# One kernel on eight cores: weight loads of the long-window programs queued one behind another's landing

## The edit

In the two long programs SyncE waits for a load to land before it issues the next, from the loads of `w_ukv` at the end of the projections to the first two of `w_out` (512 KB each, but for `w_uq_nope` of 768 KB and `w_uq_pe` of 384 KB). The order of the loads and their buffers stay. The two programs of 128 and 256 tokens stay as they are.

```diff
--- before.py
+++ after.py
@@ -446,11 +446,18 @@
                 sp.dma_start(k.norm2_rows[HALF[b]], io["norm2_rows"][b:b + 1].to_broadcast([C, T])).then_inc(mask_ld, 16)
             sp.dma_start(k.x_own, io["x_own"]).then_inc(up_ld, 16)
 
+        def gate_alone(n):
+
+            gate_load(n)
+            sp.wait_ge(gate_ld[n // 2], 16 * (n % 2 + 1))
+
         def up_loads():
 
             sp.wait_ge(KV_done, GR)
             sp.dma_start(w_uqn, io["w_uq_nope"]).then_inc(up_ld, 16)
             sp.wait_ge(RV_done, GR)
+            if not light:
+                sp.wait_ge(up_ld, 16)
             sp.dma_start(w_uqp, io["w_uq_pe"]).then_inc(up_ld, 16)
             sp.wait_ge(mla_dve, MLA_DVE["kpe"])
             for i in range(1, PAIRS):
@@ -537,37 +544,45 @@
 
         def rest_of_heavy():
 
-            gate_load(4)
-            gate_load(5)
+            sp.wait_ge(ukv_ld, 32)
+            gate_alone(4)
+            gate_alone(5)
             sp.wait_ge(at_ready, RT)
-            gate_load(2)
-            gate_load(3)
+            gate_alone(2)
+            gate_alone(3)
             sp.wait_ge(mla_pe, MLA_PE["down_sums"])
-            gate_load(6)
-            gate_load(7)
+            gate_alone(6)
+            gate_alone(7)
             up_loads()
+            sp.wait_ge(up_ld, 32)
             sp.wait_ge(bB_done, GR)
-            gate_load(KT)
-            gate_load(KT + 1)
+            gate_alone(KT)
+            gate_alone(KT + 1)
             sp.wait_ge(gate_done, 2)
-            gate_load(KT + 4)
-            gate_load(KT + 5)
+            gate_alone(KT + 4)
+            gate_alone(KT + 5)
             sp.wait_ge(mla_pe, MLA_PE["qpe_up"])
-            gate_load(KT + 2)
-            gate_load(KT + 3)
+            gate_alone(KT + 2)
+            gate_alone(KT + 3)
             sp.wait_ge(gate_done, 4)
-            gate_load(KT + 6)
-            gate_load(KT + 7)
+            gate_alone(KT + 6)
+            gate_alone(KT + 7)
             sp.wait_ge(gate_done, 6)
             branch_load(w_b, "mla_w_o", 0, w_b_ld)
+            sp.wait_ge(w_b_ld, 16)
             branch_load(w_b, "mla_w_o", 1, w_b_ld)
+            sp.wait_ge(w_b_ld, 32)
             sp.wait_ge(x_done, 4 * GR)
             token_loads()
             sp.wait_ge(level_ready, GR * NLV)
+            sp.wait_ge(mask_ld, 48)
             branch_load(w_a, "rw_w_o", 0, w_a_ld)
+            sp.wait_ge(w_a_ld, 16)
             branch_load(w_a, "rw_w_o", 1, w_a_ld)
             sp.wait_ge(v_done, TT)
+            sp.wait_ge(w_a_ld, 32)
             out_load(2)
+            sp.wait_ge(w_out_ld[1], 16)
             out_load(3)
             sp.wait_ge(gate_done, 8)
             branch_load(w_b, "mla_w_o", 2, w_b_ld)
@@ -598,6 +613,8 @@
 
         sp.wait_ge(tile_done, NT)
         sp.dma_start(w_ukv[:, 0], io["w_ukv"][:, 0]).then_inc(ukv_ld, 16)
+        if not light:
+            sp.wait_ge(ukv_ld, 16)
         sp.dma_start(w_ukv[:, 1], io["w_ukv"][:, 1]).then_inc(ukv_ld, 16)
         if light:
             rest_of_light()
```

## What the kernel has to compute

```python
def reference(...):
    xn = rms_norm(x, norm1_w)
    p = xn @ w_in                       # streams of both mixers and both gates
    p_rw, q_down, kv_down, k_pe_raw, g_a, g_b = jnp.split(p, offs, axis=-1)
    y_a = rwkv7_branch(p_rw, ...)       # token shift, LoRAs, delta-rule scan, 8 heads of 64
    y_b = mla_branch(q_down, kv_down, k_pe_raw, ...)   # low-rank q / kv, rope, causal softmax
    mixed = jax.nn.sigmoid(g_a) * y_a + jax.nn.sigmoid(g_b) * y_b
    h = x + mixed @ w_out
    return h + peer_ffn(rms_norm(h, norm2_w), ...)     # 8 heads, top 16 of 128 x 128 experts
```

## Baseline

| what | value |
|---|---|
| median of 3 runs | 454.49 us (447.0 to 457.28) |
| the profiled execution's own time | 454.39 us |
| its span, slowest core (core 4) | 453.0 us |
| spans of cores 0, 2, 6 | 443.0, 437.5, 435.8 us |
| granted TensorE clock, core 4 | 0.870 of full speed |
| PE busy | 349.6 us (77%) |
| DVE busy | 300.8 us (66%) |
| chain that ended last | PE 38%, DMA 28%, DVE 20%, issue 6% |
| hardware queue (weights) | 43.37 MB |
| instruction queue | 0.52 MB |

### Profiler output for the unedited kernel

How to read it: one execution, slowest core, us unless ns; L and a number is a source line. 1 busy time by engine, 2 the same in 40 slices (tenths; PEclk the granted TensorE clock), 3 DMA queues, 4 the chain that set the end, 5 groups by cost and what they waited for, 6 DMA issues and landing times.

```text
span 453.0 us, 9394 instructions; the slowest of 8 cores (419.9 to 453.0 us)
## 1 busy us (share of the span) xinstructions
PE 349.6 (77%) x3826; PEld 165.8 (37%) x3826; DVE 300.8 (66%) x657; ACT 150.1 (33%) x330; POOL 125.4 (28%) x144
## 2 busy tenths in 40 slices
PE   6998978989789879888998978406766667667573
PEld 2445533448656645544664534101111101111100
DVE  2688868986694578545545259999985555556553
ACT  4479696443456745521222122311110000000001
POOL 2890000001149442000000017703774433340000
PEclk9999999998899989997899998956995665666869
DMA  6917533509134161784269918999999999999992
GB/s 218 314 49 211 179 122 94 127 13 313 64 84 137 49 199 41 210 276 145 95 195 381 317 40 294 366 389 386 386 397 412 401 401 405 398 402 416 399 417 93
DMA packets 23172, 111.40 MB, mean 246 GB/s; under 512 B 2768, under 2 KB 3152, under 8 KB 15184
## 3 DMA queue, kind: packets, MB, share of 16 engines
q0 software_dynamic: 9504, 67.11, 37.7%
q1 hardware_dynamic: 13200, 43.37, 30.2%
q10 hardware_dynamic: 416, 0.23, 0.2%
HBM read 110.24 MB, written 0.26 MB: 244 GB/s over the span
## 4 chain that ended last, share of the span: by engine, by line
PE 38%; DMA 28%; DVE 20%; issue 6%; ACT 4%; POOL 1%; SPq 1%; DVEq 0%; ACTq 0%
DMA arena<-in_peer_uv_dram,arena 25%; PE ps L775 4%; PE ps L634 4%; DMA consts<-in_consts_dram 2%; PE ps L755 2%; PE ps L1935 2%; PE ps L922 2%; PE ps L912 2%; PE ps L843 2%; PE ps L899 2%; DVE arena L1419 2%; PE ps L1115 2%; PE ps L1148 2%; PE ps L764 2%; PE ps L652 2%
## 5 line engine op out<-in xcount | busy, mean ns | idle before, releaser
L1935 PE MATMUL ps<-arena 128*64 128x512 f32 x256 | 95.6, 838 | 61.9 <-DVE arena L2070 61.9
L2077 DVE CUSTOM_DVE_ANT_0 arena<-arena 128x1024 f32<-128x1024 f32 x64 | 78.5, 1226 | 46.8 <-DMA arena<-in_peer_uv_dram,arena 46.6
L2102 POOL DMA_INDIRECT arena<-in_peer_uv_dram,arena x62 | 65.1, 1050 | 160.4 <-DVE arena L2016 97.2
L1935 PEld LDWEIGHTS ps<-arena 128*64 128x64 f32 x256 | 18.2, 169 | 139.2 <-issue 139.2
L1787 POOL TENSOR_TENSOR arena<-arena,consts 128x512 f32<-128x512 f32 x20 | 26.1, 1320 | 105.9 <-PE ps L683 74.2
L1978 ACT ACTIVATE arena<-arena 128x1 f32<-128x1 f32 x64 | 13.0, 203 | 128.1 <-DVE arena L2077 128.1
L634 PE MATMUL ps<-arena 128*128 128x65 f16 (+2 forms) x408 | 50.1, 281 | 5.2 <-DVE arena L1419 5.2
L634 PEld LDWEIGHTS ps<-arena 128*128 128x128 f16 (+1 forms) x408 | 25.8, 98 | 32.1 <-issue 7.9
L1419 DVE SCALAR_TENSOR_TENSOR arena<-arena 128x1024 f16<-128x1024 f32 (+1 forms) x18 | 21.6, 1200 | 9.7 <-ACT arena L1168 9.7
L775 PE MATMUL ps<-arena 64*64 64x64 f32 x1152 | 23.3, 226 | 5.8 <-issue 5.8
L775 PEld LDWEIGHTS ps<-arena 64*64 64x64 f32 x1152 | 20.0, 138 | 20.9 <-issue 16.6
(11 more groups left out here) (334 smaller groups left out, 555.4 us busy)
## 6 DMA issues: line engine op xcount, KB each, us to landing
arena<-in_w_in_dram SPq DMA_DIRECT2D x18, 512.0 KB, 4.8
arena<-in_w_gate_dram SPq DMA_DIRECT2D x16, 512.0 KB, 7.0
arena<-in_w_q_dram SPq DMA_DIRECT2D x16, 512.0 KB, 11.0
arena<-in_w_out_dram SPq DMA_DIRECT2D x8, 512.0 KB, 5.1
arena<-in_xT_dram SPq DMA_DIRECT2D x4, 512.0 KB, 6.4
arena<-in_mla_w_o_dram SPq DMA_DIRECT2D x4, 512.0 KB, 6.4
arena<-in_rw_w_o_dram SPq DMA_DIRECT2D x4, 512.0 KB, 8.6
arena<-in_peer_uv_dram,arena POOLq DMA_INDIRECT x66, 35.1
```

Source lines behind the costliest of these rows:

```text
L1935: last = pe.matmul(ps[HALF[b], 5 + b], weights[:, j % 4], rows[s][:, D + b * T:D + (b + 1) * T], start=False, stop=j == PICKS - 1)
L2077: dve.tensor_tensor_reduce(junk, rows[s][:, 0:D], xrep, 1.0, 0.0, ALU.mult, ALU.add, dots[:, j:j + 1]).then_inc(dot_done, 1)
L2102: pool.indirect_dma_start(rows[s], None, io["peer_uv"], bass.IndirectOffsetOnAxis(ap=index[:, j:j + 1], axis=0)).then_inc(row_ld[s], 16)
```

## On the chip

New time over old: 1.0205, so slower.

The kernel after the change takes 460.02 us (median of 4 runs, 457.25 to 467.11) against 452.23 us (median of 4, 447.0 to 457.28). The ratio is 1.0205, with a 95% interval from 1.0145 to 1.0265: slower by about 2%. In some executions the cores of one die run longer than the other's at a lower granted clock, whatever the kernel; ratios and median spans are taken from the executions without that (3 of these 4), so they differ a little from the ratio of the medians of all runs.

What follows compares the result with a forecast made beforehand. The prediction took TensorE to bound the trunk from 101 to 260 us, with DMA-bound expert gathers behind passing changes on almost whole. Minus 4.5, plus 3, plus 1 us gave 453 us, range 445 to 461.

Steps and rivals of the forecast that it cites:

- the sum: Whole kernel: minus 4.5 us for TensorE's pauses, plus 3 at the query product, plus 1 for the mask.
- the stop: At the query product, TensorE, taking its work in order, stands about 3 us for the late query weights.
- eight loads at 4.2 us: Two key-weight and six gate loads, one at a time from 101.05 us, end at about 135.
- arrival at 144 to 145 us: The two query loads need 9 to 10 us more after about 135; the query product ran at 141.5.
- The pauses: TensorE's 6.6 us without a releaser in the trunk, read as code behind queued weights; 4 to 5 us should go.
- The mask, 0 to 2 us: Attention mask, needed near 200 us, lands close to its use and may cost 0 to 2 us.
- The rival that the prediction named: Loads take 5 us or more, pauses stay; TensorE loses 10 us at query product, 3 at mask: 466 us, slower chance 0.13.

## Review

### Why the prediction was wrong

The prediction was 453 us (445 to 461), within 2% and leaning to faster; the kernel takes 460.02 us, slower by 2.05% (1.45% to 2.65%). That the number lies in the range is luck, since two steps behind it were wrong.

**The main cause.** Each load now waits for the landing of the one ahead, and the query weights stand behind six gate loads, whose own products all come after the query product. A chain of ten loads takes 44 us on the 384-token cores (96.6 to 140.5 us). TensorE waited 12.9 us for the last of them on core 6, then ran the product in 5.35 us for 2.89 at a granted clock of 0.50; the mask came 7.5 us late as well. The first expert gather moved from 232.7 to 259.8 us and the core's span from 435.8 to 458.9. With the change in the 384-token program alone the kernel was slower by 1.5% (0.8% to 2.2%) with core 2 or 6 the slowest each time. With the early loads alone one at a time (key weights, six gate loads, query weights) it was slower by 0.7% (0.2% to 1.3%); with the two query loads then moved ahead of four of the gate loads it was 1.2% faster than before (0.1% to 2.3%, three runs against three, on another chip).

**The step that failed first: the sum was worked for the 512-token program only.** The prediction asked when the query weights land "in the long program". The 384-token program shares every line of the diff and reaches its query product at 128.4 us for 141.5, 13 us earlier, while its loads start only 6 us earlier (95.3 for 101.05). One at a time they land 12 us behind the product's old start on core 6 (140.5 for 128.4) and 1.5 us behind it on core 4 (143.0 for 141.5). The margin that might have hidden this was 453.0 against 437.5 us in the one trace at hand; over ten runs it was 447.1 against 436.7, about 10 us, and the change took 15 to 20.

**A second step failed, on the 512-token cores: the low clock behind the stop was put at nothing.** The prediction had eight loads at 4.2 us, which is what core 4 shows (33.5 us for eight), and arrival at 144 to 145 us for 143. The stop, put at 3 us, was 4.5 us on core 4 and 4.7 on core 0. Behind it 24 matmuls took 4.98 and 5.35 us for 2.89, and from 142 to 154 us the granted clock of core 4 was 0.57 where it had been 1.00. From the start of the query product to the next gate product the same matmuls took 11.7 and 12.1 us for 6.9, so the clock cost about 5 us, more than the stop did. With the change in the 512-token program alone, its two cores end 4 us later and the kernel is slower by 1.0% (0.3% to 1.7%).

**The pauses: rightly read, and wrongly credited.** The prediction read TensorE's pauses without a releaser as code that arrives late, and took back 4 to 5 us from them. The traces bear out the reading. The core's instruction queue moves blocks of 16 KB, and on core 4 before the change the pauses of 2.09, 3.06 and 1.46 us end at 115.4, 163.6 and 190.9 us, where such a block ends at 113.8, 162.3 and 189.6. Over the seven traces (before, the change and five variants of it), on cores 0, 2, 4 and 6, from 100 to 240 us, each of the 87 pauses of 0.5 us or more ends 1.2 to 1.6 us behind the end of a block. But one load in flight does not remove them. Added up from 100 to 240 us, their sum fell from 8.6 to 3.6 us on core 4 and stayed on core 0 (5.2 and 5.3). On 512-token cores whose early loads went out in bursts (six cores traced) it is 2.9 to 10.1 us, 6.6 on average; with these loads one at a time (eight) it is 2.6 to 7.9, 4.8 on average. That is about 2 us fewer where 4 to 5 were counted on, and one pause of 3.06 us stands there with one load in flight. Nor could what is gained ahead of the query product be set against the stop: the weights land at 143 us all the same, and TensorE, there 2.9 us earlier on core 4 (138.6 for 141.5), only waited longer. Why a block comes late when it does is not shown.

**The mask, 0 to 2 us: right for the 512-token cores.** On core 4 VectorE's idle time ahead of it was 1.64 us for 1.31; on core 6 the mask was 7.5 us late. With only the late loads one at a time (from the second half of the gate weights to the first output weights) the mask was 8.0 us late on core 6, yet the kernel was 1.1% faster than before (0.6% to 1.6%), as that core had 10 us to spare. Where this gain comes from was not found.

**The rival that the prediction named** had the right kind, late query weights and mask with 10 and 3 us lost, and was given for the wrong program: on core 6 TensorE stood 12.9 and 6.5 us. Its 466 us takes the loss from the core that was last already, and adds 13 us to the forecast of 453; added to the median of 454.49 they give 467.5, and the sum's own minus 0.5 gives 454.0.

**The price of a load.** One load of 512 KB at a time took 3.4 to 5.4 us from issue to landing on core 6 (eight loads from 96.6 to 133.1 us), 4.8 in the middle, and 3.6 to 4.9 on core 4. The Trainium skill, page "DMA: Bandwidth & Descriptors", section "Anatomy of one DMA — SWDGE (gpsimd) path", fits a fixed 2.0 us plus the bytes at 436 GB/s, for loads issued from GpSimd; by it these loads, issued from SyncE, would take about 3.2 us, an estimate, and a chain of eight 26 us where the trace shows 36.6. The quickest of them comes near it and the middle does not, so the trace's own figure is the one to multiply.

### What to carry to other kernels

When loads are made to wait for each other, the queue's order becomes the order of arrival: sort it by the time of first use, and put what is needed next ahead of what merely has its buffer free. A change to code that several programs share is priced for each, at each one's own deadlines, and the margin between cores is taken from many runs, not from the profiled one. Add to a stop of TensorE what it runs at the low clock behind it, here about 5 us behind a stop of 4.5. And when the end of a wait is set by a transfer, time gained ahead of the wait only makes it longer.

### What the runs showed of the hardware

A stop of only 2.1 us on core 0, with the early loads alone one at a time, was followed by the same half speed as the stop of 12.9 us: 5.34 against 2.89 us for 24 matmuls. A stop of 1.7 us on core 4, with the change in the 512-token program alone, gave 4.24 us, and one of 1.5 us on core 0 of the same trace, behind a pause of 0.85 us and 0.4 us of work, gave 5.07; one of 0.46 us on core 2, with the query loads ahead, changed nothing (2.86 us). The Trainium skill, page "TensorE: Matmul & The Clock Gate", section "What's actually happening", says that a clock gate lets half of the array's clock pulses through when TensorE has not been busy of late; the granted clock of 0.50 from 141 to 146 us agrees.

Loads in flight together share their cost: before the change, core 6 moved 273 GB/s over 95 to 110 us, 4.1 MB and so nearly all of its eight loads of 512 KB, where one at a time they took from 96.6 to 133.1 us, at 115 GB/s (4.19 MB in 36.6 us).

TensorE seems to stand still at times until its own next instructions have come. It paused for up to 4.16 us with nothing in the profile that it waited for (core 0, with the change in the 384-token program alone), and each pause of 0.5 us or more between 100 and 240 us, 87 on the cores of the two long programs, ended 1.2 to 1.6 us behind a 16 KB block of the instruction queue. In the profile such a pause stands as "issue", without a releaser.
